# Attention with ScalarE's copy of transposed weights ahead of the newest exponential, and the last finishes ahead of slab splits

## The diff under test

In ScalarE's loop over the units the copy of the transposed weights, and the rounding of finished outputs ahead of it, move from behind the exponentials to the front of the step. After the loop the last rounding stands ahead of the split of the second slab. In VectorE's loop the last groups of `mix_rest` are taken up within the loop, and the split of the first slab moves one step earlier: from between the finishes of the last two units to ahead of both.

```diff
@@ ScalarE
                 for u in range(len(us) + 2):
+                    if u - 1 in MIX_UNIT[l]:
+                        mix_high(MIX_UNIT[l].index(u - 1))
+                    if u >= 2:
+                        kind, t, h = us[u - 2]
+                        nk = (TOK if t >= 2 else CTX) // P
+                        act.wait_ge(*sig("probsT_ps").at((l, u - 2)))
+                        if u >= 4:
+                            act.wait_ge(*sig("o_ps").at((l, u - 4)))
+                        nc.scalar.activation(probsT[:, u % 2, 0:nk, :], acc[0][:, 0:nk * P]..., ACT.Copy).then_inc(*sig("probsT").did((l, u - 2)))
                     if u < len(us):
...
                                 ins.then_inc(*sig("exp").did((l, u)))
-                    if u >= 2:
-                        kind, t, h = us[u - 2]
-                        nk = (TOK if t >= 2 else CTX) // P
-                        act.wait_ge(*sig("probsT_ps").at((l, u - 2)))
-                        if u >= 4:
-                            act.wait_ge(*sig("o_ps").at((l, u - 4)))
-                        nc.scalar.activation(probsT[:, u % 2, 0:nk, :], acc[0][:, 0:nk * P]..., ACT.Copy).then_inc(*sig("probsT").did((l, u - 2)))
...
-                    if u - 1 in MIX_UNIT[l] and u - 1 < len(us):
-                        mix_high(MIX_UNIT[l].index(u - 1))
                     if u == len(us) - 1:
                         split.up_to(slab_at[("out", l, 0, 0)])
...
+                mix_high(len(MIX_UNIT[l]) - 1)
                 split.up_to(slab_at[("out", l, 0, 1)])
-                for i in range(len(mix_groups(l))):
-                    if i >= len(MIX_UNIT[l]) or MIX_UNIT[l][i] >= len(us):
-                        mix_high(i)
+                for i in range(len(MIX_UNIT[l]), len(mix_groups(l))):
+                    mix_high(i)
@@ VectorE
-                    if u - 1 in MIX_UNIT[l] and u - 1 < len(us):
+                    if u - 1 in MIX_UNIT[l]:
                         mix_rest(MIX_UNIT[l].index(u - 1))
-                    if u == len(us) + 1:
+                    if u == len(us):
                         split.up_to(slab_at[("out", l, 0, 0)])
-                for i in range(len(mix_groups(l))):
-                    if i >= len(MIX_UNIT[l]) or MIX_UNIT[l][i] >= len(us):
-                        mix_rest(i)
+                for i in range(len(MIX_UNIT[l]), len(mix_groups(l))):
+                    mix_rest(i)
                 split.up_to(slab_at[("out", l, 0, 1)])
```

More of the change, by code:

```diff
@@ L1822, in _ @@
                 for u in range(len(us) + 2):
+                    if u - 1 in MIX_UNIT[l]:
[6 more added lines that the diff above has]
+                            act.wait_ge(*sig("o_ps").at((l, u - 4)))
+                        nc.scalar.activation(probsT[:, u % 2, 0:nk, :], acc[0][:, 0:nk * P].rearrange("p (s q) -> p s q", s=nk), ACT.Copy).then_inc(*sig("probsT").did((l, u - 2)))
                     if u < len(us):
@@ L1835, in _ @@
                                 ins.then_inc(*sig("exp").did((l, u)))
-                    if u >= 2:
-                        kind, t, h = us[u - 2]
-                        nk = (TOK if t >= 2 else CTX) // P
-                        act.wait_ge(*sig("probsT_ps").at((l, u - 2)))
-                        if u >= 4:
-                            act.wait_ge(*sig("o_ps").at((l, u - 4)))
-                        nc.scalar.activation(probsT[:, u % 2, 0:nk, :], acc[0][:, 0:nk * P].rearrange("p (s q) -> p s q", s=nk), ACT.Copy).then_inc(*sig("probsT").did((l, u - 2)))
                     for g in range(1, len(MOD_GROUPS[l])):
```

## What the kernel has to compute

```python
def sdpa(q, k, v, scale):
    s = jnp.einsum("bhgqd,bhgkd->bhgqk", q, k).astype(jnp.float32) * scale
    p = jax.nn.softmax(s, axis=-1).astype(v.dtype)
    return jnp.einsum("bhgqk,bhkv->bhgqv", p, v)

# differential attention: two softmaxes a head, combined, then a norm over the head
o = o[:, :, 0] - lam.astype(o.dtype) * o[:, :, 1]
o = rmsnorm(o, gain, 1e-5) * (1.0 - lam_init)
# each layer
x = x + mod[2] * (jnp.concatenate([oa, ob, og], axis=-1) @ w_out[l])
# then a dense SwiGLU (layer 0) or a top-2-of-8 expert SwiGLU (layer 1), gated and added
```

## The kernel as it stood

| what | value |
|---|---|
| time, median of 3 runs | 1857.73 us (1854.12 to 1860.91) |
| the profiled execution | 1855.14 us, its span 1853.3 us |
| TensorE matmul busy | 1782.8 us, 96% |
| VectorE busy | 1240.6 us, 67% |
| ScalarE busy | 1000.0 us, 54% |
| attention of layer 0, 250 to 345 us | 84.83 us of matmul in 95 us |
| attention of layer 1, 960 to 1005 us | 40.81 us of matmul in 45 us |

### One profiled run, no edit

How to read it: one execution, slowest core, us unless ns; L and a number is a source line. 1 busy time by engine, 2 the same in 40 slices (tenths; PEclk the granted TensorE clock), 3 DMA queues, 4 the chain that set the end, 5 groups by cost and what they waited for, 6 DMA issues and landing times.

```text
span 1853.3 us, 25782 instructions
## 1 busy us (share of the span) xinstructions
PE 1782.8 (96%) x9086; PEld 1429.4 (77%) x9086; DVE 1240.6 (67%) x1456; ACT 1000.0 (54%) x1167; POOL 100.8 (5%) x148
## 2 busy tenths in 40 slices
PE   6999999999999999999999899999999999999997
PEld 3888745778888888887746778888888888888886
DVE  3665566453334332664565698989899889889997
ACT  4543355353221222553345577777777777777775
POOL 0264000000000000034000000000000000000000
PEclk9999999999999999999999899999999999999999
DMA  9322177222224222331276299999999999999997
GB/s 345 107 68 83 56 257 232 92 70 90 92 95 132 85 86 80 92 110 64 83 253 214 80 335 366 368 359 345 363 369 358 340 366 365 372 328 360 367 361 268
DMA packets 213164, 410.30 MB, mean 221 GB/s; under 512 B 13760, under 2 KB 62016, under 8 KB 213056
## 3 DMA queue, kind: packets, MB, share of 16 engines
q1 hardware_dynamic: 213056, 408.76, 63.3%
HBM read 407.66 MB, written 1.05 MB: 221 GB/s over the span
## 4 chain that ended last, share of the span: by engine, by line
PE 89%; DVE 4%; ACT 3%; issue 2%; DMA 1%; SPq 0%; POOL 0%; ACTq 0%; DVEq 0%
PE acc L843 26%; PE acc L917 20%; PE acc L847 13%; PE acc L921 10%; PE tmp L983 2%; PE acc L995 2%; PE acc L1307 1%; PE acc L1087 1%; PE tmp L1136 1%; PE acc L1065 1%; PE acc L983 1%; PE tmp L837 1%; PE tmp L1170 1%; PE tmp L1285 1%; DVE w_lo L460 1%
## 5 line engine op out<-in xcount | busy, mean ns | idle before, releaser
L2040 DVE TENSOR_TENSOR w_lo<-e_raw,w_hi 128x2048 fp32r<-128x2048 f32 (+1 forms) x288 | 599.1, 2110 | 70.6 <-ACT w_hi L1542 69.7
L1542 ACT ACTIVATE w_hi<-e_raw 128x2048 fp32r<-128x2048 f32 (+1 forms) x288 | 504.9, 1775 | 148.4 <-PE acc L847 148.3
L917 PE MATMUL acc<-w_hi,hT_hi 128*128 128x512 f32 (+3 forms) x752 | 294.3, 393 | 2.2 <-ACT w_hi L457 1.5
L917 PE MATMUL acc<-w_hi,hT_lo 128*128 128x512 f32 (+3 forms) x752 | 288.2, 385 | 0.0
L843 PE MATMUL acc<-w_hi,hg_hi 128*128 128x512 f32 x704 | 278.5, 396 | 3.1 <-issue 1.6
L843 PE MATMUL acc<-w_hi,hg_lo 128*128 128x512 f32 x704 | 274.4, 390 | 0.0
L460 DVE TENSOR_TENSOR w_lo<-raw,w_hi 128x2048 fp32r<-128x2048 f32 (+2 forms) x68 | 152.9, 2265 | 109.9 <-ACT w_hi L457 108.5
L921 PE MATMUL acc<-w_lo,hT_hi 128*128 128x512 f32 (+3 forms) x752 | 196.4, 383 | 2.2 <-DVE w_lo L460 2.2
L847 PE MATMUL acc<-w_lo,hg_hi 128*128 128x512 f32 x704 | 189.0, 390 | 0.9 <-DVE w_lo L2040 0.9
L457 ACT ACTIVATE w_hi<-raw 128x2048 fp32r<-128x2048 f32 (+2 forms) x68 | 125.6, 1869 | 87.5 <-PE acc L921 87.5
L917 PEld LDWEIGHTS acc<-w_hi,hT_hi 128*128 128x128 f32 x752 | 142.5, 189 | 34.2 <-issue 2.6
(11 more groups left out here) (325 smaller groups left out, 2383.8 us busy)
## 6 DMA issues: line engine op xcount, KB each, us to landing
e_raw<-moe_w_gate SPq DMA_DIRECT2D x183, 512.0 KB, 6.3
e_raw<-moe_w_up SPq DMA_DIRECT2D x180, 512.0 KB, 6.3
e_raw<-moe_w_down SPq DMA_DIRECT2D x176, 512.0 KB, 6.1
raw<-w_mod SPq DMA_DIRECT2D x86, 512.0 KB, 4.8
raw<-w_in SPq DMA_DIRECT2D x44, 512.0 KB, 4.7
raw<-ffn_w_gate SPq DMA_DIRECT2D x22, 512.0 KB, 4.0
raw<-ffn_w_up SPq DMA_DIRECT2D x22, 512.0 KB, 5.0
raw<-ffn_w_down SPq DMA_DIRECT2D x20, 512.0 KB, 5.1
```

The source lines that it names most:

```text
L917: nc.tensor.matmul(bank[:, 0:bb - a], st[:, k0 + kk, t * P:(t + 1) * P], hi[:, kk, a:bb], start=(first and kk == 0 and st is st_hi), stop= ...
L1542: ins = nc.scalar.activation(hi, src, ACT.Copy)
L2040: ins = tt(lo, src, hi.bitcast(F32), ALU.subtract)
```

## Timing with the edit

Run time went down by 0.83%.

The changed kernel took 1842.22 us (median of 4 runs, 1840.45 to 1843.72) against 1857.58 us before. The ratio is 0.9917, with a 95% interval of 0.9904 to 0.9929, so it is faster by 0.71% to 0.96%. The profiled execution's span is 1838.7 us against 1853.3 us. Timed once more later, the changed kernel took 1844.60 us against 1858.02 us, a ratio of 0.9921 (0.9907 to 0.9936).

The account below looks back on a forecast made before the run. The prediction took TensorE to bound the attention stages and behind them; 1857.7 us less 6 us for the earlier copy plus 1 us for the stage ends gave 1852.7 us, range 1847.5 to 1858.5 us.

Parts of the forecast that it names:

- The bound: Two attention stages: TensorE is the busiest engine, its largest named wait 12.5 us for the copy of transposed weights.
- The mechanism: ScalarE's queue, attention stages: copy put first runs at about 279.3 to 279.9 us, delaying no exponential; VectorE's combination then releases TensorE's transposes.
- The size: Both attention stages: half of TensorE's 12.5 us of waits for the copy comes back, about 6 us.
- The slip of the exponentials: ScalarE, attention stages: where transposes come late, the exponential slips by up to one copy, 0.59 us.
- the only step that was followed through: Layer 0, TensorE's wait until 282.10 us: nearly the whole 0.91 us of idling goes with the copy first.
- The end of the stage: Last finishes: VectorE's 2.28 us split makes TensorE wait earlier; minus 0.3 to plus 0.7 us a layer, 1 us lost.
- Downstream: Behind each attention stage: TensorE stays the limit and no work is added, so what is won should last.

## Review

### Why the prediction fell short

The main cause of the measured gain is the place of the copy. With ScalarE's copy of the transposed weights alone moved ahead of the exponentials, the kernel took 1847.05 us against 1857.54 us, ratio 0.9939 (0.9922 to 0.9956): that is 10.5 us, where the whole change gained 15.4 us (1842.22 against 1857.58 us). Before, the copy stood behind two exponentials in ScalarE's queue, and TensorE waited 12.5 us for it in fifteen waits. With all of the change but that copy it took 1856.35 us, no measurable difference.

- **The bound.** The prediction said that TensorE bounds the stage and that its largest named wait, 12.5 us over both layers, is for the copy. Both traces agree, and 12.5 us became 2.3 us with the copy alone moved.
- **The mechanism.** It said that the copy was late only by its place in ScalarE's queue, fits into a gap ahead of the exponential, and is then followed closely by VectorE's combination of weights. The trace of the changed kernel shows just that: the copy runs at 276.46 to 277.06 us, the exponential still waits 0.15 us for its minimum, and the transposes start at 278.34 us, just behind the combination, which ended at 278.28 us.
- **The size, the step that failed.** "I let half of the 12.5 us come back, about 6 us." By the times the copy alone gave 10.5 us. With it the two stages fell by 11.4 us, from 156.9 to 145.5 us. TensorE's idle time in them fell by 8.8 us, from 16.3 to 7.5 us: 10.2 us of waits for the copy went and 1.4 us for the combination, in three waits, came. Its busy time fell by 2.6 us for the same work, which is taken up below. The half was a discount for waits expected close behind, though the only step that was followed through gave nearly its whole wait back. The slip of the exponentials that it allowed for cost nothing that the waits show: the scores that need a unit's exponential come two steps later, and TensorE's named waits for exponentials stayed at 0.2 us or less in each layer. A second wait could have been followed in the trace before, the longest in layer 0:

```profile
269.49 1.13 PE L1282 MATMUL tmp<-dakT,daqT 64*128 64x512 f32 x4
...
270.45 0.75 DVE L2474 SCALAR_TENSOR_TENSOR probs<-probs,unit_stats 128x512 f32<-128x512 f32 x1
...
271.99 0.63 PE L983 MATMUL acc<-const,probs 128*128 128x128 f32 x4 [1.36 <-ACT probsT L1842]
```

  TensorE was free at 270.62 us and the combination was done at 271.20 us, so 0.58 us of this wait belongs to the combination and 0.78 us to the copy. With the copy alone moved, TensorE did wait 0.63 us for the combination there, the longest such wait, so this way of sizing held.
- **The busy time.** The prediction had no term for the clock. In layer 1's end the kernel before ran three groups of matmuls partly at the lower of TensorE's two clock levels (1.2 instead of 2.4 GHz), a mean of 0.66 in the stretch from 996 to 1000 us. Its timeline:

```profile
997.21 1.03 PE L983 MATMUL acc<-const,probs 128*128 128x128 f32 x4 [0.67 <-ACT probsT L1842]
998.03 1.81 PE L1307 MATMUL acc<-pj,probsT 128*128 128x64 f32 x8
999.63 1.06 PE L983 MATMUL tmp<-const,pj 128*128 128x128 f32 x4
```

  The same groups in the changed kernel, at full clock, are 1.6 us shorter together:

```profile
984.66 0.63 PE L983 MATMUL acc<-const,probs 128*128 128x128 f32 x4 [0.41 <-ACT probsT L1831]
985.13 1.00 PE L1307 MATMUL acc<-pj,probsT 128*128 128x64 f32 x8
986.12 0.63 PE L983 MATMUL tmp<-const,pj 128*128 128x128 f32 x4
```

  With the copy alone moved these groups ran at full clock too, but the low clock then stood just behind the stage, a mean of 0.57 from 996 to 1000 us, where the projection begins. Only with the whole change was it gone from this place. From layer 1's first scores to the first matmul of line 843 in the expert part the trace has 116.1 us before, 113.1 us with the copy alone, 113.2 us with the whole change but the split, 113.4 us with the split and the copy moved but the roundings late, and 110.6 us in both traces of the whole change. So of the 11.4 us that the stages lost with the copy alone about 1.4 us came back behind them, and the end order is worth more in layer 1 than its stage shows. That the shorter waits at the end of the stage keep the clock up is argued from these traces; no run changed the clock by itself.

  The Trainium skill ("TensorE: Matmul & The Clock Gate", Part 1: The HAM clock gate) says that the array's clock falls to half when TensorE has idled and is released by activity. The trace before agrees only in part: ahead of the fall stand waits of 1.31 and 0.67 us for the copy, but TensorE worked between them.

- **The end of the stage, the second miss.** The prediction took it that the split, which now stands ahead of both of the last two finishes, only moves a wait of TensorE to an earlier place, and counted 1 us lost in all. The new order gained: the stages took 145.5 us with the copy alone and 143.6 us with everything, beside what layer 1 gains just behind its stage. The finish delayed by the split does hold TensorE, by 0.7 us in layer 0 and 0.2 us in layer 1, but the wait behind the last finish fell from 1.2 to 0.4 us in each. The prediction did not see that this needs the earlier roundings. With everything but VectorE's split moved, TensorE waited 1.8 us for the last finish in each layer and the kernel took 1846.38 us. With the split and the copy moved but the roundings left late, TensorE waited 1.7 us for a finish and the kernel took 1846.62 us, against 1844.60 us for the whole change on the same chip; the intervals of these two overlap, and the stages, 145.9 and 143.7 us, tell them apart. With VectorE's part alone it took 1859.77 us, ratio 1.0008 (0.9998 to 1.0018).
- **Downstream.** "What is won should last" held: the 13.3 us of the stages reached the end, where the span was 14.6 us shorter. The other 1.3 us are 0.7 us that stood ahead of the first stage already and 0.6 us between and behind the stages.

What stays open is the rest. The medians fell by 15.4 us the first time and by 13.4 us the second, with the stages at 143.6 and 143.7 us. The stages account for 13.3 us. The 2 us between the two times are of the size by which single runs of one kernel differ, and no run tells them apart from a real effect. Nor is the 4.8 us between the medians of the copy alone and of the whole change fully placed: the traces show 1.9 us of it in the stages and about 1.2 us just behind the second.

### What to carry to other kernels

In a loop that is pipelined over units, put at the front of an engine's queue the operation whose result the busiest engine needs soonest, and the newest unit's work, which has steps of slack, behind it: here one moved copy of 0.6 us took 10.2 us of waits off TensorE. Size such a change by following several of its waits to whatever releases them next, instead of discounting them all. At the end of a stage, look at when a long operation that is moved ahead of short ones can start: here the split of 2.28 us helped, by about 2 us in the stages, where an earlier rounding on another engine let it start 0.46 us ahead of the matmul whose finish waits behind it, and not at all where it started 0.52 us after.

### What the runs showed of the hardware beyond this

Stretches of low granted clock moved without any change of the work near them. In the kernel before, the projection behind layer 0's attention ran at a mean of 0.68 over its first 4.6 us, and from the start of its first to the start of its twelfth matmul it took 4.0 us (342.37 to 346.37 us); in the changed kernel it took 2.63 us (334.09 to 336.72 us) at full clock. But the changed kernel then had such a stretch at about 394 to 400 us, at 0.72. Sixteen transposes took 3.46 us there, and the same sixteen 1.97 us in the kernel before (at 405.30 us), though TensorE had waited equally long ahead of them, 2.27 and 2.25 us. So a wait of that length did not decide by itself whether the clock fell. Of the two stretches only the one in layer 1 was a gain that lasted.

Small differences between variants, of 1 or 2 us, can be no more than such a stretch. Comparing stages by their first and last instructions tells the two apart only if one also looks just behind the boundary: with the copy alone the stretch had slid there.
